# Fifteen of 128 retrieval slots per prompt tile summed by VectorE instead of TensorE

### What does this kernel compute?

```python
def peer(x, wq, subkeys, U, V):                       # cut
    ...
    top_s, sel = lax.top_k(cand_s, PK_TOPK)           # 16 for each of 8 heads
    idx = jnp.take_along_axis(cand_i, sel, axis=-1)
    gate = jax.nn.softmax(top_s, axis=-1)
    act = jax.nn.gelu(jnp.einsum('thed,td->the', U[idx], xt))
    return jnp.einsum('the,thed->td', (gate * act), V[idx])
...
x = layer_norm(DEEP_ALPHA * x + ch, lw['ln2_w'], lw['ln2_b'])
```

### What was edited?

Slots 13, 21, 29, ... 125 of each prompt tile (every eighth, from the second eight on) get no diagonal and no matmul. VectorE adds weight x V row to an SBUF tile `accP`, two slots after the slot's dot product, and signals `s_sum`, which frees the ring buffer. At the tile's end one more VectorE operation merges `accP` into the residual sum. The counts of `s_dg` and `s_free`, and the place in the ring of diagonals, count TensorE's slots alone.

```diff
+        accP = sb("accP", [P, D])
...
+        by_dve = lambda j: j < SLOTS * NT and j % SLOTS >= 8 and j % 8 == 5
...
+        BEHIND = 2
...
-                    if j >= R:
-                        pool.wait_ge(s_free, j - R + 1)
+                    if j >= R and by_dve(j - R):
+                        pool.wait_ge(s_sum, dve_before[j - R + 1])
+                    elif j >= R:
+                        pool.wait_ge(s_free, pe_before(j - R + 1))
...
 (TensorE's gather)
+                    if by_dve(j):
+                        continue
+                    pe.wait_ge(s_dg, pe_before(j + 1))
...
 (ScalarE's gather)
                     act.wait_ge(s_w, j + 1)
+                    if by_dve(j):
+                        continue
...
 (VectorE's spread)
+                merge = which and n == P
+                if merge:
+                    link(dve.scalar_tensor_tensor(x, xin_, ALPHA, accP[:, :], ALU.mult, ALU.add))
...
 (VectorE's dots)
+                    if j % SLOTS >= BEHIND and by_dve(j - BEHIND):
+                        add_row(j - BEHIND)
...
+            def add_row(i):
+                row, weight = Vr[:, i % R, :], wgt[:, i % RC:i % RC + 1]
+                dve.wait_ge(s_w, i + 1)
+                if dve_before[i] % dve_before[SLOTS] == 0:
+                    link(dve.tensor_scalar(accP[:, :], row, weight, None, ALU.mult), s_sum)
+                else:
+                    link(dve.scalar_tensor_tensor(accP[:, :], row, weight, accP[:, :], ALU.mult, ALU.add), s_sum)
```

More of the change, by code:

```diff
@@ L1471, in phase_peer @@
         wsel = sb("wsel", [P, PKH, NB])
+        by_dve = lambda j: j < SLOTS * NT and j % SLOTS >= 8 and j % 8 == 5
+        dve_before = [0]
+        for j in range(SLOTS * NT + PKH):
+            dve_before.append(dve_before[-1] + by_dve(j))
+        pe_before = lambda j: j - dve_before[j]
+        BEHIND = 2
         s_ld, s_sp, s_aff = m.s_ld, m.s_sp, m.s_aff
@@ L1500, in phase_peer @@
         s_gel, s_w, s_dg = sem("gel"), sem("w"), sem("dg")
-        s_free = sem("free")
+        s_free, s_sum = sem("free"), sem("sum")
         s_y, s_yo = sem("y"), sem("yo")
@@ L1740, in gather @@
                     j = SLOTS * t + at
-                    pe.wait_ge(s_dg, j + 1)
+                    if by_dve(j):
+                        continue
+                    pe.wait_ge(s_dg, pe_before(j + 1))
                     pe.wait_ge(s_row[j % R], 16 * (j // R + 1))
                     for a in range(2):
-                        mm = pe.matmul(acc[:, a, :], dg[:, j % DG, :], Vr[:, j % R, a * 512:(a + 1) * 512],
+                        mm = pe.matmul(acc[:, a, :], dg[:, pe_before(j) % DG, :], Vr[:, j % R, a * 512:(a + 1) * 512],
                                        start=(at == 0), stop=(at == SLOTS - 1), skip_group_check=True)
@@ L1857, in gather @@
                     act.wait_ge(s_w, j + 1)
-                    if j >= DG:
-                        act.wait_ge(s_free, j - DG + 1)
-                    act.activation(dg[:, j % DG, :], c("ident"), ACT.Copy, scale=wgt[:, col]).then_inc(s_dg, 1)
+                    if by_dve(j):
+                        continue
+                    n = pe_before(j)
+                    if n >= DG:
+                        act.wait_ge(s_free, n - DG + 1)
+                    act.activation(dg[:, n % DG, :], c("ident"), ACT.Copy, scale=wgt[:, col]).then_inc(s_dg, 1)
             schedule(gather, finish, attend, head, prep)
@@ L1882, in spread @@
                 v = lambda j: st[0:n, which, j:j + 1]
+                merge = which and n == P
+                if merge:
+                    link(dve.scalar_tensor_tensor(x, xin_, ALPHA, accP[:, :], ALU.mult, ALU.add))
                 for a in range(2):
                     cs = slice(a * 512, (a + 1) * 512)
-                    last = dve.scalar_tensor_tensor(x[:, cs], xin_[:, cs], ALPHA, add[:, a, :], ALU.mult, ALU.add, accum_out=v(a))
+                    last = dve.scalar_tensor_tensor(x[:, cs], xin_[:, cs], 1.0 if merge else ALPHA, add[:, a, :], ALU.mult, ALU.add,
+                                                    accum_out=v(a))
                 link(last, s_read)
@@ L1991, in finish @@
                 if step == 1:
[L1992 to L1995, removed]
+                    dve.wait_ge(s_free, pe_before(SLOTS * (t + 1) if t < NT else SLOTS * NT + PKH))
                     if t + 1 < NT:
```

### What does the profiler show before the change?

How to read it: one execution, slowest core, us unless ns; L and a number is a source line. 1 busy time by engine, 2 the same in 40 slices (tenths; PEclk the granted TensorE clock), 3 DMA queues, 4 the chain that set the end, 5 groups by cost and what they waited for, 6 DMA issues and landing times.

```text
span 1987.4 us, 24191 instructions
## 1 busy us (share of the span) xinstructions
PE 1680.9 (85%) x8090; PEld 871.3 (44%) x8090; DVE 1408.4 (71%) x3119; ACT 816.3 (41%) x2304; POOL 938.9 (47%) x825
## 2 busy tenths in 40 slices
PE   8996866776777888998889999789899978999776
PEld 5862326555544333463334445334444433345331
DVE  2778734655676878767877786887778687785766
ACT  0121223434223555444455544454555444443442
POOL 3888625666403444444434444444443444434541
PEclk9998977889878899999899999889999999988988
DMA  7553221222156999999999999999999999998996
GB/s 259 163 190 122 70 85 54 82 67 76 44 216 270 402 421 419 406 405 405 410 420 400 396 405 414 417 410 399 381 422 418 396 421 410 421 396 314 422 401 264
DMA packets 103337, 620.76 MB, mean 312 GB/s; under 512 B 12100, under 2 KB 15556, under 8 KB 36272
## 3 DMA queue, kind: packets, MB, share of 16 engines
q0 software_dynamic: 85792, 580.97, 73.3%
q1 hardware_dynamic: 17424, 38.27, 5.4%
HBM read 613.53 MB, written 5.59 MB: 312 GB/s over the span
## 4 chain that ended last, share of the span: by engine, by line
PE 31%; DMA 18%; DVE 15%; ACT 3%; issue 3%; POOL 0%; POOLq 0%; ACTq 0%; DVEq 0%
PE ps L1744 22%; DMA p_ring<-in_peer_uv_dram,p_idx 17%; DVE p_ring L1981 6%; PE ps L1691 4%; PE ps L1667 2%; PE ps L1637 1%; ACT p_dg L1860 1%; DVE share L1900 1%; DMA p_ring<-in_peer_uv_dram,p_idr 1%; ACT L1854 1%; ACT p_wgt L1856 1%; PE ps L1639 1%; DVE share L1885 1%; DVE p_junk L1889 1%; DVE share L1904 1%
## 5 line engine op out<-in xcount | busy, mean ns | idle before, releaser
L1744 PE MATMUL ps<-p_ring,p_dg 128*128 128x512 f32 x2048 | 984.1, 634 | 152.5 <-ACT p_dg L1860 145.2
L1577 POOL DMA_INDIRECT p_ring<-in_peer_uv_dram,p_idx x512 | 594.1, 1160 | 811.7 <-PE ps L1744 699.6
L1981 DVE CUSTOM_DVE_ANT_0 p_ring<-p_ring,share 128x1024 f32<-128x1024 f32 x512 | 616.4, 1225 | 288.0 <-DMA p_ring<-in_peer_uv_dram,p_idx 283.2
L1744 PEld LDWEIGHTS ps<-p_ring,p_dg 128*128 128x128 f32 x2048 | 400.8, 202 | 698.6 <-issue 443.4
L1854 ACT ACTIVATE p_gel<-p_dot 128x1 f32<-128x1 f32 x512 | 103.2, 202 | 592.3 <-DVE p_dot L1981 591.2
L1860 ACT ACTIVATE p_dg<-table_long,p_wgt 128x128 f32<-128x128 f32 x512 | 205.7, 402 | 16.7
L1856 ACT ACTIVATE p_wgt<-p_gel,p_gate 128x1 f32<-128x1 f32 x512 | 150.8, 295 | 16.6
L274 PE MATMUL ps<-xT,w_ring 128*128 128x268 f32 x448 | 103.5, 394 | 9.4 <-DMA xT<-in_xT_dram 6.8
L299 PE MATMUL ps<-w_ring,xT 128*128 128x512 f32 (+1 forms) x224 | 104.3, 622 | 5.4 <-ACT kv L401 5.4
L1142 POOL TENSOR_TENSOR w_out<-w_out,share 128x512 f32<-128x512 f32 x56 | 71.7, 1280 | 64.0 <-ACT share L1039 62.9
L274 PEld LDWEIGHTS ps<-xT,w_ring 128*128 128x128 f32 x448 | 86.2, 193 | 26.8 <-issue 6.7
(11 more groups left out here) (401 smaller groups left out, 1913.5 us busy)
## 6 DMA issues: line engine op xcount, KB each, us to landing
w_ring<-in_w_in_dram SPq DMA_DIRECT2D x5, 2048.0 KB, 10.0
p_ring<-in_peer_uv_dram,p_idx POOLq DMA_INDIRECT x512, 10.1
w_out<-in_w_out_dram SPq DMA_DIRECT2D x2, 2048.0 KB, 10.7
wq<-in_pk_wq_dram SPq DMA_DIRECT2D x1, 4096.0 KB, 13.9
xT<-in_xT_dram SPq DMA_DIRECT2D x4, 536.0 KB, 6.6
kv<-in_w_in_dram SPq DMA_DIRECT2D x1, 2048.0 KB, 12.4
w_out<-q_rows POOLq DMA_DIRECT2D x8, 256.0 KB, 3.5
share<-in_x_tok_dram SPq DMA_DIRECT2D x4, 512.0 KB
```

Of the source, the lines that this page charges most:

```text
L1577: pool.indirect_dma_start(out=dst, out_offset=None, in_=io[table], in_offset=bass.IndirectOffsetOnAxis(ap=at, axis=0)).then_inc(s_to, 16)
L1744: mm = pe.matmul(acc[:, a, :], dg[:, j % DG, :], Vr[:, j % R, a * 512:(a + 1) * 512], start=(at == 0), stop=(at == SLOTS - 1), skip_group_ ...
L1981: dve.tensor_tensor_reduce(Ur[:, r, :], Ur[:, r, :], x, 1.0, 0.0, ALU.mult, ALU.add, dot[:, j % RC:j % RC + 1]).then_inc(s_dot, 1)
```

### How fast was the old version?

| | |
|---|---|
| median of the timed runs | 1983.06 us |
| the profiled execution | 1989.54 us, span 1987.4 us |
| busy share of the span: PE, VectorE, ScalarE, GpSimd | 85%, 71%, 41%, 47% |
| chain that ended last: PE, DMA, VectorE | 31%, 18%, 15% |
| granted TensorE clock, mean | 0.918 |
| gathers | 512 + 8, 580.97 MB on the software queue |

### Faster or slower?

Run time went up by 1.2%.

The changed kernel took 2012.40 us (median of 4 runs, 2010.45 to 2013.36), the kernel before 1988.32 us (4 runs, 1982.94 to 1996.49) in the same comparison: ratio 1.0116, 95% interval 1.0072 to 1.0161. It is slower, where a gain of 23 us was forecast.

The account below looks back on a forecast made before the run. Gathers, at 422 GB/s at best, were taken to set the pace where the change acts, held back where TensorE is full; 26 us regained less 3 us on VectorE gave 23 us gained, 1960 us, 1942 to 1984 in 8 cases of 10.

Parts of the forecast that it names:

- a gain of 23 us: Whole kernel: 26 us regained by relieving TensorE less 3 us lost on VectorE, giving 1960 us.
- The price of the additions: VectorE: 60 additions and four merges, 78 us of work, mostly in idle time; last merge and late dots cost 3 us.
- The gain, forecast at 26 us: Gathers where TensorE is full: three projection stretches give back some 4 us each, the slow-clock one 6, scattered waits about 8.
- The clock, a rival for the loss: TensorE, theory set up for the experiments: with less to do it is granted a lower clock, which takes the gain.
- The strongest way to the other side: Ring of seven: VectorE's slots free two dots late, 0.5 us for each of 60, 2013 us; slower by over 1%: 0.11.

### Why was the prediction wrong?

**The main cause.** The kernel became slower because the additions stand in VectorE's order between a group's last dot product and its next top-k piece, where VectorE has just caught up with the gathers and the next group's rows are about to wait (a group is four slots; between groups VectorE computes a piece of the top-k). The delay goes on through the ring: the weights of the group behind an addition come later, so do TensorE's products, and its four buffers came free 0.8 to 0.9 us later after their rows' landing than before (9.87, 9.28, 8.41 and 7.47 us instead of 9.06, 8.35, 7.52 and 6.65; with the additions put beside TensorE's full work 9.96, 9.23, 8.37 and 7.35, with short ones 8.98, 8.41, 7.59 and 6.78). Adding the same 60 additions to the kernel before, with TensorE still doing every slot, made it 1.14% slower (2010.25 us against 1989.99 us; interval 0.82 to 1.46%), as the whole change did (1.16%). Cutting them to 16 columns in the changed kernel took the loss away (1990.71 us, 1.0016).

**The price of the additions, forecast at 3 us, was 20 us.** The forecast said that VectorE, busy 40 us of 50 where it also computes the top-k, had room for 43, so that only the last merge and some late dot products would cost time. The share was right: mostly 40 to 44 us after. What failed is reading the idle rest as room. VectorE's idle time lies ahead of the last two rows of a group, where it waits for a gather (0.6 to 0.7 us and 1.1 to 1.2 us on average before the change, about 0.2 us ahead of each of the first two); at the group's start it is behind. In the group behind an addition the first dot product began 2.35 us after its row's landing before the change and 3.46 us after it. So the additions' 72 us could only partly use the idle time, and each cost 20.3 / 60 = 0.34 us. Shortening 60 dot products at the same place, with nothing else touched, gave 9 us (1975.99 us against 1985.11 us): the same effect with the other sign, at half the size.

The Trainium skill, "Perfetto Trace Analysis", section "Tensor Engine Instruction (MATMUL, LD_WEIGHTS)", says that VectorE works its queue strictly in order. The timeline agrees: the top-k piece started at 1207.71 us, 0.03 us after the addition ended, and the next dot product at 1210.67 us.

**The gain, forecast at 26 us, was nothing that could be measured.** The forecast had TensorE's work for a group and its share of the next tile's query projection fall from 10.44 to 9.58 us on average, under the gathers' 9.94 us. That happened: groups of four slots took 6.87 us and groups of three 5.15 us, with 3.57 us of projection. What failed is the step from there to time won: that wherever TensorE was full, what the gathers lacked against their best rate of 422 GB/s would come back. With the 60 slots left out of the sum altogether, so that TensorE was relieved and VectorE paid nothing, the kernel took 1984.78 us against 1985.11 us (0.9993, 0.9961 to 1.0025, so a gain of 8 us at most). The trace of that run shows one reason: the skipped slot's buffer was free 5.6 us earlier after its landing (2.44 us, 8.03 before), but the gather that follows in it started 5.30 us after that instead of 0.34, since gathers are issued in order and the slot ahead of it came free no earlier (8.62 us after landing, 8.71 before). The stretches with projections show no gain either in the three full tiles: from the landing of slot 60 to that of slot 112 the gathers took 402.0 us in all before and 402.4 us with the slots left out (388 us at their best rate). In the last tile it was 142.2 and 138.0 us, but 134.0 and 142.4 us, the other way round, when both kernels also multiplied a tile of zeros in TensorE's idle time: single traces differ there by as much. Which wait takes the place of TensorE's in those stretches was not settled.

That TensorE does not set the pace outside the projections is shown the other way round too: 139 us of additional matmuls in its idle time there left the kernel at 1.0014 (0.9982 to 1.0045). In the last tile's projections it does, as far as single traces can tell: TensorE was busy throughout, and the gathers' rate over those 50 us was 320 GB/s at a granted clock of 0.76 before, 356 at 0.86 with the slots left out, and 391 at 0.93 in the kernel before with the additional matmuls. No run's time shows what that is worth. The Trainium skill, "Perfetto Trace Analysis", section "Identifying the Most-Contended Engine", holds matmul busy time for a bad measure of TensorE's headroom and asks for the flops against the peak and the weight loads' share instead. This case agrees for the kernel as a whole: by matmul time TensorE stood at 85% and VectorE at 71%, by weight loads TensorE stood at 44%, and VectorE was the one whose work moved the time.

**The clock, a rival for the loss, falls.** The mean granted clock fell from 0.918 to 0.895, and a diagonal product took 663 ns instead of 634. But with the additions cut to 16 columns the clock stayed as low (0.900 over ten runs) and the loss was gone, and with the additions put beside TensorE's full work it was 0.915 and the loss was all there. With the slots left out and products of a zero tile filling TensorE's idle time the mean clock rose from 0.901 to 0.927 while the time stayed (1984.78 us in both).

**The strongest way to the other side** that the forecast named gave 2013 us, near the 2012.4 measured, but that is luck, since its mechanism was another: buffers that come free too late because VectorE adds a slot two dot products behind. In the changed kernel's trace such a buffer came free 7.92 us after its row's landing, and 8.03 us before the change, when TensorE freed it. With the additions cut to 16 columns and the freeing at the same place in the order the kernel stood at 1.0016. With the additions moved one dot earlier the kernel took 2003.01 us (1.0056, 1.0028 to 1.0085); that run shortens both the freeing and the delay of the next group, and doesn't part them.

### What carries over to other kernels?

An engine that works in order has room only where its idle time is: look in the timeline at what comes right before and right behind the place where work is put, not at the busy share. Before work is moved from a busy engine to another, try each half alone: leaving it out prices the relief (here nothing measurable, 8 us at most), doing it besides prices the burden (here 20 us). A buffer freed early in a ring filled in order gains little while the one ahead of it is still held: here the gather into it started 5.30 us after the freeing instead of 0.34 us.

### What did the runs show of the hardware?

Over 24 runs of the kernel before, mean clock and time went together (0.916 in the slowest, 1998.37 us, and 0.924 in the fastest, 1977.23 us; correlation -0.76), yet raising the mean clock from 0.921 to 0.939, by filling TensorE's idle time outside the projections, did not shorten the kernel. Among those ten filled runs clock and time still went together (0.934 in the slowest, 1997.64 us, and 0.944 in the fastest, 1976.85 us; correlation -0.95). What links the two from run to run was not shown.

An addition of 128x1024 f32 with a weight per partition took 1.28 us, and TensorE's four matmul records of a slot 1.72 us in a full group: per slot VectorE is no slower, and the loss is one of place and order.
